# Moving stick-breaking's input loads into the mLSTM stage, and loading the projection's last three weight blocks together

**Profile.** One profiled execution on the slowest core, in us unless ns is written; L12 is line 12 of the kernel. 1 busy time (PEld: TensorE's weight loads), 2 busy tenths in 40 slices (PEclk: granted clock), 3 DMA queues, 4 the chain that ended last, 5 costly groups with the idle time before them and its releaser, 6 DMA issues. The chain is left out here.

```text
span 1022.2 us, 15504 instructions; the slowest of 8 cores (1005.8 to 1022.2 us)
## 1 busy us (share of the span) xinstructions
PE 889.2 (87%) x6277; PEld 826.2 (81%) x6277; DVE 423.9 (41%) x720; ACT 371.8 (36%) x626; POOL 210.1 (21%) x266
## 2 busy tenths in 40 slices
PE   5999999999799998975059998986879599999994
PEld 4999889988699998975047997864459499999994
DVE  5442132104521022132058885656655455553422
ACT  5553121302113122132128871543554355543320
POOL 3881000000000000012036662020214222110113
PEclk9999999999989998987558998987788689889998
DMA  8523335433463255279719412728507045555621
GB/s 221 163 89 124 105 97 152 141 102 93 104 186 107 70 156 156 72 226 256 190 31 246 113 41 51 205 98 305 189 30 267 37 156 173 166 165 168 195 92 43
DMA packets 80560, 142.51 MB, mean 139 GB/s; under 512 B 30582, under 2 KB 64984, under 8 KB 71784
## 3 DMA queue, kind: packets, MB, share of 16 engines
q1 hardware_dynamic: 68552, 108.96, 37.0%
q0 software_dynamic: 3472, 25.17, 8.0%
q10 hardware_dynamic: 8464, 7.38, 2.4%
HBM read 112.25 MB, written 35.50 MB: 145 GB/s over the span
## 5 line engine op out<-in xcount | busy, mean ns | idle before, releaser
L842 PE MATMUL pj_PP<-pj_WH,pj_XHf 128*128 128x384 f32 (+2 forms) x448 | 143.8, 321 | 12.7 <-DVE pj_XLf L621 12.6
L843 PE MATMUL pj_PP<-pj_WL,pj_XHf 128*128 128x384 f32 (+2 forms) x448 | 141.4, 316 | 0.0
L844 PE MATMUL pj_PP<-pj_WH,pj_XLf 128*128 128x384 f32 (+2 forms) x448 | 141.2, 315 | 0.0
L2540 DVE TENSOR_TENSOR ml_WL<-ml_WR,ml_WH 128x2048 fp32r<-128x2048 f32 x35 | 80.4, 2298 | 56.3 <-ACT ml_WH L2484 56.2
L2590 PE MATMUL ml_PP<-ml_IH,ml_WH 128*128 128x264 f32 x320 | 97.8, 306 | 5.6 <-DVE ml_IL L2549 3.0
L842 PEld LDWEIGHTS pj_PP<-pj_WH,pj_XHf 128*128 128x128 f32 x448 | 87.4, 195 | 14.2 <-DVE pj_XLf L621 6.0
L614 DVE SCALAR_TENSOR_TENSOR pj_WL<-pj_WR,pj_g_pre,pj_WH 128x384 fp32r<-128x384 f32 (+2 forms) x88 | 43.4, 559 | 130.6 <-ACT pj_WH L498 124.3
L2592 PE MATMUL ml_PP<-ml_IH,ml_WL 128*128 128x264 f32 x320 | 96.9, 303 | 0.0
L2591 PE MATMUL ml_PP<-ml_IL,ml_WH 128*128 128x264 f32 x320 | 96.8, 302 | 0.0
L843 PEld LDWEIGHTS pj_PP<-pj_WL,pj_XHf 128*128 128x128 f32 x448 | 87.5, 195 | 0.0
L844 PEld LDWEIGHTS pj_PP<-pj_WH,pj_XLf 128*128 128x128 f32 x448 | 87.2, 195 | 0.0
(11 more groups left out here) (418 smaller groups left out, 1976.5 us busy)
## 6 DMA issues: line engine op xcount, KB each, us to landing
ml_WR<-in_w_up SPq DMA_DIRECT2D x16, 1024.0 KB, 5.7
ml_WR<-in_w_down SPq DMA_DIRECT2D x16, 1024.0 KB, 5.3
pj_XRf<-in_x_turned ACTq DMA_DIRECT2D x6, 1024.0 KB, 8.5
pc_K<-scratch_kX POOLq DMA_DIRECT2D x12, 512.0 KB, 26.2
pb_K<-scratch_kX SPq DMA_DIRECT2D x12, 512.0 KB, 9.6
scratch_kX<-pj_KH SPq DMA_DIRECT2D x18, 256.0 KB, 3.2
scratch_kX<-pj_KL SPq DMA_DIRECT2D x18, 256.0 KB, 3.8
ml_WR<-in_w_out SPq DMA_DIRECT2D x4, 1024.0 KB, 9.2
```

Source lines behind the costliest of these rows:

```text
L842: pe.matmul(out, tokens(XH, *x), hi, start=(k == 0), stop=False)
L843: pe.matmul(out, tokens(XH, *x), lo, start=False, stop=False)
L844: return pe.matmul(out, tokens(XL, *x), hi, start=False, stop=(k == KD - 1))
L2540: dve.tensor_tensor(WL[b % RW][:, :], WR[b % RW][:, :], WH[b % RW][:, :].bitcast(F32), ALU.subtract).then_inc(wl_ok, 1)
```

**Timings so far.**

- median of 3 runs: 1019.86 us (1014.05 to 1091.06)
- the profiled execution: 1023.87 us, span of its slowest core 1022.2 us
- TensorE busy: 889.2 us, 87% of the span
- VectorE, ScalarE, POOL busy: 423.9, 371.8, 210.1 us
- mean granted TensorE clock, core 2: 0.902
- DMA: 142.51 MB, mean 139 GB/s
- `pc_K` loads by POOL: 12 of 512 KB, median 26.2 us to landing
- `pc_V` load by POOL: 3072 KB, 22.7 us to landing
- mLSTM stage on core 2: 505.4 to 533.6 us

**Task.**

```python
h = rmsnorm(x, g_pre_mix)
qa, ka, va, oa, ig, lf, qb, kb, vb, qc, kc, vc = project(h, w_in, b_igate, b_fgate)
h_a = mlstm(qa, ka, va, ig, lf, ...)          # 4 heads x 64, chunks of 128
y_b = dilated_prompt(qb, kb, vb)              # 6 heads x 64, softmax
y_c = sb_prompt(qc, kc, vc, b_sb)             # 6 heads x 64, stick-breaking:
#   z = q k^T * scale + bias; a = sigmoid(z) * product of sigmoid(-z) over the later keys; a @ v
x = x + rmsnorm(merge(h_a, oa, y_b, y_c, g_mlstm, w_out), g_post_mix)
u = relu(rmsnorm(x, g_pre_mlp) @ w_up)
x = x + rmsnorm(square(u) @ w_down, g_post_mlp)
```

**Patch.** The raw, high and low parts of the last two weight blocks (`qA`, `kA`) get places of their own in memory that the projection's input tiles `XHf`, `XLf` and the input buffers leave free once the block `vA` (`SUMS`) is done. The loads of `oA`, `qA` and `kA` are all issued when `vA`'s products are done; before, `qA` and `kA` were issued one block later. POOL loads only the keys `K0` in the projection, after the last weights have landed. Queries, values, `K1` and `K2` are issued by SyncE in the mLSTM stage, behind that stage's own inputs. One small transpose for the gates is put three groups of products earlier.

```diff
--- before.py
+++ after.py
@@ -75,7 +75,8 @@
     ("kA", "queries", [(KA, VA)]),
 ]
 WIDE = 384
-TAIL_PLACES = {"oA": (0, 512), "qA": (256, 0), "kA": (512, 256)}
+TAIL_PLACES = {"oA": (0, 512)}
+FREED_PLACES = ("qA", "kA")
 KEY_ROWS = {"kC": 0, "kB": 3}
 QUERY_ROWS = {"qC": 0, "qB": 3, "qA": 6, "kA": 8}
 SPLIT = ("kC", "kB", "qC", "qB")
@@ -168,7 +169,14 @@
         XHf = m.sb("XHf", [P, KD, SEQ - OWN], F32R)
         XLf = m.sb("XLf", [P, KD, SEQ - OWN], F32R)
         XRf = m.over("XRf", [P, KD, SEQ - OWN], nc.sbuf_base - 4 * KD * (SEQ - OWN))
-        assert others <= stick.first and stick.end <= nc.sbuf_base, (others, stick.first, stick.end, nc.sbuf_base)
+        piece = 4 * KD * OWN
+        assert others + 3 * piece <= stick.first and stick.first_free <= nc.sbuf_base - piece and stick.end <= nc.sbuf_base
+        freed_at = (others, others + piece, others + 2 * piece, nc.sbuf_base - piece)
+        freed = {}
+        for i, name in enumerate(FREED_PLACES):
+            high, low = freed_at[2 * i], freed_at[2 * i + 1]
+            freed[name] = (m.over(f"WH_{name}", [P, KD * OWN], high, F32R), m.over(f"WL_{name}", [P, KD * OWN], low, F32R),
+                           m.over(f"WR_{name}", [P, KD * OWN], low))
         XH, XL, XR = (XHf, XHo), (XLf, XLo), (XRf, XRo)
         WH = m.sb("WH", [P, 2 * KD * WIDE], F32R)
         WL = m.sb("WL", [P, 2 * KD * WIDE], F32R)
@@ -344,7 +352,11 @@
 
         def part(x, s, k, a, e):
 
-            n, first = columns(STAGES[s]), place(x, s)
+            n = columns(STAGES[s])
+            if STAGES[s][0] in FREED_PLACES:
+                own = freed[STAGES[s][0]][0 if x is WH else 1 if x is WL else 2]
+                return own[:, k * n + a:k * n + e]
+            first = place(x, s)
             return x[:, first + k * n + a:first + k * n + e]
 
         block = ctx.enter_context(nc.Block())
@@ -353,9 +365,12 @@
         def _(sp):
             def weights(s):
                 n = columns(STAGES[s])
-                first = place(WR, s)
-                sp.wait_ge(mm_ok, end_of[min(s - 2, len(STAGES) - 4)] + 1)
-                sp.dma_start(WR[:, first:first + KD * n], A[f"w_{STAGES[s][0]}"]).then_inc(w_in[s % 2] if s < len(STAGES) - 1 else last_w_in, 16)
+                if STAGES[s][0] in FREED_PLACES:
+                    to = freed[STAGES[s][0]][2][:, :]
+                else:
+                    to = WR[:, place(WR, s):place(WR, s) + KD * n]
+                sp.wait_ge(mm_ok, end_of[min(s - 2, SUMS)] + 1)
+                sp.dma_start(to, A[f"w_{STAGES[s][0]}"]).then_inc(w_in[s % 2] if s < len(STAGES) - 1 else last_w_in, 16)
 
             part_rows = (WIN - DT) // 8
 
@@ -421,10 +436,11 @@
                 if u == start_of[SUMS - 1]:
                     for c in range(len(KX)):
                         keys_of(c)
-                if u in end_of and end_of.index(u) + 3 < len(STAGES):
+                if u in end_of and end_of.index(u) <= SUMS:
                     weights(end_of.index(u) + 2)
-                if u == end_of[-4]:
-                    weights(len(STAGES) - 1)
+                if u == end_of[SUMS]:
+                    weights(SUMS + 3)
+                    weights(SUMS + 4)
                 store(u)
                 if start_of[SUMS] < u <= end_of[SUMS]:
                     keys_of(u - start_of[SUMS] + len(KX) - 1)
@@ -476,10 +492,8 @@
             pool.wait_ge(mm_ok, end_of[SUMS] + 1)
             for i in range(2):
                 pool.wait_ge(k_out[i], stored(turned, key_stores, max(u for u in turned if units[u][0] < SUMS and nth[u] % 2 == i)))
-            pool.wait_ge(w_in[0], 16 * ((len(STAGES) - 3) // 2))
-            stick.load_queries(pool, S)
             pool.wait_ge(last_w_in, 16)
-            stick.load_rest(pool, S)
+            stick.load_first(pool, S)
 
         @block.scalar
         def _(act):
@@ -806,7 +820,7 @@
                 if (c, k) == (2, 6):
                     pe.wait_ge(pre_v, PRE_MR + 3)
                     pe.transpose(pre[0:CH4, 3 * P:4 * P], flat(mr[:, 0:NT, :]), ident[:, :]).then_inc(pre_p, 1)
-                if (c, k) == (3, 2):
+                if (c, k) == (2, 7):
                     pe.wait_ge(pre_v, PRE_GT)
                     pe.transpose(pre[:, 2 * P + CH4:2 * P + 2 * CH4], GT[:, :], ident[0:CH4, 0:CH4]).then_inc(pre_p, 1)
 
@@ -950,6 +964,7 @@
             sp.dma_start(gm[:, :, :].rearrange("p h e -> p (h e)"), row_bcast(A["g_mlstm"], P)).then_inc(gm_in, 16)
             sp.dma_start(O["p_m"][0:1, :], mr[0:1, NT, :]).then_inc(o_out, 16)
             ahead.load(sp, A)
+            ahead.load_rest(sp, S)
             sp.wait_ge(uc_ok, 1)
             for odd in range(2):
                 cols = slice(odd * HD, (odd + 1) * HD)
@@ -1166,7 +1181,9 @@
             self.end += 4 * math.prod(shape[1:])
             return nc.alloc_sbuf_tensor_at(f"pc_{name}", shape, dt, offset=self.end - 4 * math.prod(shape[1:]))
 
-        self.K = [at(f"K{g}", [P, 2, SEQ], F32R) for g in range(PAIRS)]
+        self.K = [at("K0", [P, 2, SEQ], F32R)]
+        self.first_free = self.end
+        self.K += [at(f"K{g}", [P, 2, SEQ], F32R) for g in range(1, PAIRS)]
         self.V = at("V", [P, NT, NC])
         self.QH, self.QL = (at(x, [P, HC, OWN], F32R) for x in ("QH", "QL"))
         self.b_in, self.q_in, self.v_in = (nc.alloc_semaphore(f"pc_{x}") for x in ("b_in", "q_in", "v_in"))
@@ -1180,11 +1197,11 @@
         assert nc.sbuf_base == self.end
         self.UC, self.bsb = sb("ma_UC", [P, HA, P]), sb("pc_bsb", [P, HC])
 
-    def load_queries(self, eng, S):
+    def load_first(self, eng, S):
+        keys_in(eng, S, 0, 0, self.K[0], self.k_in[0])
+
+    def load_rest(self, eng, S):
         queries_in(eng, S, 0, self.QH, self.QL, self.q_in)
-
-    def load_rest(self, eng, S):
-        keys_in(eng, S, 0, 0, self.K[0], self.k_in[0])
         eng.dma_start(self.V[:, :, :], S["vC"][0:SEQ, :].rearrange("(b p) n -> p b n", p=P)).then_inc(self.v_in, 16)
         for g in range(1, PAIRS):
             keys_in(eng, S, 0, g, self.K[g], self.k_in[g])
```

**Outcome.** The kernel now needs 3.4% less time.

The changed kernel took 981.74 us (median of 4 runs, 978.45 to 997.0) beside 1016.95 us before (median of 4, 1013.12 to 1091.06). The ratio is 0.9655 with a 95% interval of 0.9589 to 0.9721, so the change saves about 35 us. On another chip it was 985.98 us (4 runs) with a ratio of 0.9676, interval 0.9566 to 0.9787. In every run here disturbed executions (one die at a lower clock) are left out of the ratios but not out of the medians.

What follows compares the result with a forecast made beforehand. The prediction took TensorE near the change to be held by transfers, not its own work. Gains of 20 + 6 + 3 = 29 us less a 4 us charge gave net 25 us and 995 us, range 985 to 1008.

Steps and rivals of the forecast that it cites:

- POOL no longer holds the projection's end: Projection's end: only the first keys, 2.1 MB, stay on POOL's queue, so the mLSTM stage begins near 478 instead of 505 us.
- TensorE's wait of 25.3 us at the start of the mLSTM stage: TensorE's wait for POOL's mask and identity goes, except some 5 us for the last stores to land; worth 20 us.
- Loading the last three weight blocks together: Projection's tail: landed weights no longer set when splitting starts, so about 6 of 12.0 us of waits for split weights go.
- The transpose three matmul groups earlier: Projection: VectorE returns to evictions almost 4 us earlier, worth about 3 of TensorE's 5.3 us wait.
- Loads under the mLSTM stage: mLSTM stage: 8.9 MB now run under it and SyncE must issue all before its part of the end; 4 us charged.
- the way to no gain: Forecast's rival: SyncE's stalled issue lengthens the mLSTM stage 12 us, last stores wait 12 us; 1021 us; chance within 2% 0.26.
- The 10.5 MB said to run past TensorE's end: Projection's end before the change: 10.5 MB of loads run past TensorE's finish, where the first keys alone should be in before.

**Why the gain was forecast and came out larger than the range.**

The prediction was 995 us, 985 to 1008. The changed kernel took 981.74 us: the direction and the main mechanism were right, the sum of 25 us was too small by 10. (The other 3 us between 995 and 981.74 are the median of before, 1019.86 us at the forecast and 1016.95 us with a fourth run.) Below, the "split" of a weight block is the start of VectorE's work on its low part. The "tail" is the stretch from the split of block oA, the third last, to the start of the mLSTM stage.

**What pays: POOL no longer holds the projection's end. Right, and shown.** Before, POOL issued 9.4 MB of stick-breaking's keys and values near the end of the projection, and all engines waited at the barrier until they had landed. The twelve loads of keys on core 2, the last issued at 467.6 us:

```profile
DMA to landing us min/median/max: 6.8/26.2/35.8
```

So the last landed at 503.4 us, and POOL's next stage begins at 505.44; on all eight cores it begins 2.0 to 2.1 us after the last landing. With the loads moved alone, weights and transpose as before, the kernel took 989.99 us, a ratio of 0.9674, against 0.9655 for the whole change; the tail fell from 63.4 to 35.6 us. This is the main cause, 28 of the 35 us. That it is POOL's wait and not the traffic was shown by giving 4.7 MB of the loads back to the end of the projection: on POOL's queue the split of the last weights and the next stage lay 17.7 us further apart than in the changed kernel, on ScalarE's queue 3.7 us, with the data still in flight.

**The step that failed: of TensorE's wait of 25.3 us at the start of the mLSTM stage, all but some 5 us go, worth 20 us.** The term was mis-sized; the move of the loads is worth 28 us. It was read from core 2, whose wait was the smallest of the eight: 25.3 to 34.8 us, 31.7 in the mean. Core 2 lost the rest earlier, in 12.0 us of waits for split weights, where the other cores had 3.2 to 9.3. There ScalarE waited 9.8 us for a store that ran beside the same loads; with the loads moved alone it waited 1.7. The two waits together were 37.3 us on core 2 and 37.9 in the mean, and moving the loads alone brought them to 11.2 us, a gain of 26.7. So the 6 us that the forecast gave to the weights were the loads' as well.

**Loading the last three weight blocks together: of the 12.0 us of waits for split weights about 6 go. Wrong in its net.** The first part came as said: the stretch from the oA to the qA split fell from 15.8 to 9.4 us. But the next one, to the kA split, rose from 8.8 to 12.9 us, and beside the loads alone (35.6 us for the tail) the changed kernel's 34.4 us leave 1.2 us. The early weights let POOL issue the first keys at 438 us in the mean of the cores, instead of 453 with the loads alone. These 2.1 MB then met the store of block oA's first rows, on whose buffer ScalarE waited 8.3 to 9.1 us before it could split the last weights. With the first keys moved away too, that wait was 1.5 us on seven of eight cores and the qA to kA stretch 6.0 us. The forecast had such a wait only in its rival, and for the projection's last stores. The Trainium skill ("DMA: Bandwidth & Descriptors", SWDGE vs HWDGE vs iDMA) says that transfers issued by GpSimd and by the other engines use different queues inside the same DMA engines; the 8 us, lost by a store on SyncE's queue to keys on POOL's, agree with shared engines.

**The transpose three matmul groups earlier: worth about 3 of a 5.3 us wait of TensorE. Too small.** Alone it shortened the stretch from the vB split to the vA split from 115.8 to 110.3 us. All six profiles with it lie at 109.2 to 111.4, both without it at 114.3 and 115.8. The wait itself was priced well: its mean over the cores fell by 3.5 us. Left out was the granted clock, which was 0.92 to 0.96 behind the wait on all cores and 1.00 on seven of eight once the transpose had moved; the 2 us beyond the wait are put down to it, but no run shows them alone.

**Loads under the mLSTM stage: a charge of 4 us, as SyncE must issue them all before the stage can end. Not paid.** The stage took 27.9 us before and 28.0 us after. The 8.9 MB stand behind the stage's own inputs in the same queue, and SyncE had issued them 0.6 to 3.6 us before it was needed again. The reason for the charge was sound, only not reached: with 2.1 MB more in front, the stage took 35.2 us, and SyncE's issuing was what its end waited for. So the way to no gain that the forecast named, SyncE stalled by the queue in front of it, stood at most 3.6 us away, and in a second profile of the changed kernel one core had less than 0.1 us left.

Forecast 20 + 6 + 3 - 4 = 25 us; measured 28 + 1 + 5 - 0 = 34 us, beside 35 in the medians. The split between the first two depends on the order, since the weights were never loaded together without moving the loads; their sum, 26 forecast and 29 measured, doesn't. So of the miss of 10 us some 3 lie in the tail, 2 in the transpose and 4 in the charge.

Three figures of the forecast don't hold as they stand, though the sum doesn't rest on them. The 10.5 MB said to run past TensorE's end were 9.4: 6.3 MB of keys and 3.1 of values, since the queries had been issued near 441 us on core 2 and had landed. Its terms ahead of the mLSTM stage, 29 us, give a start near 476 us and not 478; on core 2 the stage began at 461.8. And the way to no gain, with both delays of 12 us, gives 1018 us (1020 - 20 - 6 + 12 + 12) and not 1021. What stays open is why the stretch around the transpose differs by 2 us among kernels that have it.

**What to carry to other kernels.**

Loads that a later stage needs don't belong on POOL's queue ahead of a barrier, unless they land before the other engines get there: the barrier waits for them. Put them on SyncE's queue right behind the next stage's own inputs, and watch two limits: what stands ahead of these inputs delays them, and the engine that issues must be through before the stage needs it again. When a wait is to be priced, read it on all cores, and see what its removal starts earlier and what that meets.

**What the runs showed of the hardware that I had not expected.**

- Loads issued by POOL held the barrier until they had landed: the next stage began 2.0 to 2.1 us past the last landing before, and 1.7 us past it with queries and values late on POOL. Loads issued by ScalarE held it only until they were issued (next stage at 478.5 us, data landing until 496.2), and so did SyncE's (changed kernel, core 6: next stage at 499.0 us, the last keys landing until 515.3).
- A small load (`ma_AK`, 256 KB) took 8.9 to 11.9 us over the cores beside 4.7 MB on another engine's queue, and 3.0 to 4.8 us with the large loads behind it on its own. The issues themselves were slower too: 3.87 us for `ma_OX` instead of 0.62.
- Eight key loads of 512 KB took SyncE 12.31 us to issue behind 4.7 MB (core 6), and 15.27 us behind 6.8 MB (core 3). Nearly all of it was the first of the eight, 7.84 and 10.90 us; each of the others took 0.6.
